# Fourier mixers on folded token tiles, a three-tile MLP entry and a new order of the first loads

### Which function is being tuned?

```python
def fourier_mixer(h, w_out, b_out):
    b, L, D = h.shape
    hg = h.astype(jnp.float32).reshape(b, L, N_FGROUPS, D // N_FGROUPS)   # 4 groups of 256 channels
    f = jnp.fft.fft2(hg, axes=(1, 3), norm="ortho").real
    return f.reshape(b, L, D).astype(h.dtype) @ w_out + b_out

def sq_relu_mlp(h, w1, w2):
    return jnp.square(jax.nn.relu(h @ w1)) @ w2                            # 1024 -> 4096 -> 1024
```

### What does the change do?

- In the Fourier layers the token tile t and the tile half a sequence away are multiplied in one PSUM accumulation: with the same table for their sum, with a negated channel table (`ncsd`) for their difference. Even output positions come from the sums, odd ones from the differences, so each `positions` has four matmuls of 512 columns in place of eight. The first step has two token tiles for each result where it had one.
- Work goes by channel group (`unit(g, s)`, five units for each group) in place of token tile. Cores with five short sequences need other partners, so VectorE copies four token tiles to `hS` at places that a loaded value gives (`swap`).
- Copies to `Y`, sums, and the middle column (taken out of `Y` by GpSimd) follow in a new order; the results are written to every second position. The position tables come through the weight slots.
- Each MLP starts with three output tiles that follow the parts of `hT`; the third goes to the banks `PM`.
- The first loads: the conditioning first, all eight tiles of `x` without waits, then the small tables.

```diff
+PAIRS = ((0, 4), (1, 5), (2, 6), (3, 7), (8, 9))
...
+        def folded(g, s):
+            return Y[:, (0, 4, 1, 5, 8)[s]:(3, 7, 4, 8, 10)[s]:2 if s < 4 else 1, g, :]
+        def outputs_of(view, r):
+            if r < 2:
+                return view[:, r:1024:2]
+            return view[:, 1024:1280].rearrange("p (n two) -> p two n", two=2)
+        def computed(view, r):
+            cols, _, _ = part_of(r)
+            return view[:, cols] if r < 2 else view[:, cols].rearrange("p (two n) -> p two n", two=2)
...
         def sp_program(sp):
+            sp.dma_start(out=condT.rearrange("p k u -> p (k u)"), in_=cond_d).then_inc(S["ld_cond"], tick("ld_cond", by=16))
             sp.dma_start(out=cb, in_=cb_d).then_inc(S["ld_cb"], tick("ld_cb", by=16))
+            for k in range(8):
+                n = "ld_x%d" % k
+                sp.dma_start(out=x[:, k, :], in_=xT_d[k * 128:(k + 1) * 128, :]).then_inc(S[n], tick(n, k, by=16))
             sp.dma_start(out=sm, in_=sm_d).then_inc(S["ld_sm"], tick("ld_sm", by=16))
+            sp.dma_start(out=pair_s, in_=pair_d).then_inc(S["ld_pair"], tick("ld_pair", by=16))
             sp.dma_start(out=rows, in_=rows_d.partition_broadcast(128)).then_inc(S["ld_rows"], tick("ld_rows", by=16))
-            sp.dma_start(out=condT.rearrange("p k u -> p (k u)"), in_=cond_d).then_inc(S["ld_cond"], tick("ld_cond", by=16))
-            for k in range(8):
-                n = "ld_x%d" % (k % 4)
-                if k >= 4:
-                    sp.wait_ge(S[n], 16)
-                sp.dma_start(out=x[:, k, :], in_=xT_d[k * 128:(k + 1) * 128, :]).then_inc(S[n], tick(n, k, by=16))
...
             def dft(i):
                 sp.wait_ge(S["m1"], at("m1", i - 1, 0))
+                sp.dma_start(out=csd_s, in_=csd_d.rearrange("(l p) c -> p l c", p=128)).then_inc(
+                    S["ld_dft0"], tick("ld_dft0", i, by=16))
+                sp.dma_start(out=dB_s.rearrange("p c q k -> p (c q k)"), in_=dftB_d).then_inc(
+                    S["ld_dft1"], tick("ld_dft1", i, by=16))
+                sp.wait_ge(S["h1T"], at("h1T", i - 1, 31))
+                sp.dma_start(out=ncsd_s, in_=ncsd_d.rearrange("(l p) c -> p l c", p=128)).then_inc(
+                    S["ld_dft2"], tick("ld_dft2", i, by=16))
...
+            def middle_columns(i):
+                pool.wait_ge(S["m2"], at("m2", i - 1, 7))
...
+                for g, late in ((0, 0), (1, 0), (2, 0), (0, 1), (1, 1), (3, 0), (2, 1), (3, 1)):
...
+                    t = slice(8, 10) if late else slice(0, 8)
+                    at_ = slice(128 + 32 * g, 129 + 32 * g)
+                    pool.tensor_copy(out=nyq[:, t, 32 * g:32 * g + 1], in_=Y[:, t, g, at_]).then_inc(
+                        S["nyq"], tick("nyq", i, g, late))
+                    pool.wait_ge(S["nyq"], at("nyq", i, g, late))
+                    pool.memset(Y[:, t, g, at_], 0.0).then_inc(S["nyqz"], tick("nyqz", i, g, late))
...
-                    pool.wait_ge(S["ld_dft3"], at("ld_dft3", i, 1, 3))
-                    for pc in range(4):
+                    for m in range(4):
+                        fetch(dftA_d[m])
+                    fetch(fno_w[j, 0])
+                    middle_columns(i)
+                    for pc in range(1, 4):
                         fetch(fno_w[j, pc])
                 for pc in range(16):
                     fetch(w1[i, pc])
-                    if i < 3:
+                    if i < 3 and pc == 1:
+                        ada(i + 1, 0)
+                    if i < 3 and pc:
                         ada(i + 1, pc)
...
+            def first_three(i, wv, wv1):
+                q = nmlp(i)
+                if i % 2 == 0:
+                    pe.wait_ge(S["gcp"], at("gcp", i // 2, 2))
+                for r in range(3):
+                    cols, _, width = part_of(r)
+                    outs = (PA[0][:, cols], PA[1][:, cols], third[r][:, 0:width])
+                    for turn in ((0, 1, 2),) if r < 2 else ((0,), (1,), (2,)):
+                        for k in range(8):
+                            if 0 in turn:
+                                pe.wait_ge(S["hT"], at("hT", q, 8 * r + k))
+                            for o in turn:
+                                if (o, r, k) == (2, 2, 0):
+                                    pe.wait_ge(S["rt3"], at("rt3", i, 0))
+                                w = wv[:, k, o * 128:(o + 1) * 128] if o < 2 else wv1[:, k, 0:128]
+                                ins = mm(outs[o], w, hT[:, k, cols], k == 0, k == 7)
+                        if turn[-1] == 2:
+                            ins.then_inc(S["m1"], tick("m1", i, "third", r))
+                        else:
+                            ins.then_inc(S["m1"], tick("m1", i, turn[0]))
+                    if r == 0:
+                        norm_stats(q, 2)
...
+                n0, wv0 = weights(8, 256)
+                n1, wv1 = weights(8, 256)
+                first_three(i, wv0, wv1)
+                release(n0, "m1", i, 1)
+                pe.wait_ge(S["rt"], at("rt", i, 1))
+                linear(1, wv1, 128, 8, 0, hT, True, True).then_inc(S["m1"], tick("m1", i, 3))
+                release(n1, "m1", i, 3)
+                if i < 3:
+                    pe.wait_ge(S["mods"], at("mods", i, 1))
+                    pe.wait_ge(S["rt3"], at("rt3", i, 2))
+                    ada(i + 1, 0)
+                    ada(i + 1, 1)
+                for pc in range(2, 16):
                     n, wv = weights(8, 256)
+                    for oo in range(2):
                         ft = pc * 2 + oo
+                        pe.wait_ge(S["rt"], at("rt", i, ft - 2 if ft > 4 else 0))
                         linear(ft % 2, wv, oo * 128, 8, 0, hT, True, True).then_inc(S["m1"], tick("m1", i, ft))
...
+                def unit(g, s, members=(0, 1)):
+                    bank = PM[bank_of(g, s)]
+                    pairs = ((0, 2), (0, 2), (1, 3), (1, 3), (4, 4))[s]
+                    odd = ((0, 0), (1, 1), (0, 0), (1, 1), (0, 1))[s]
+                    k0 = 128 - 32 * g
...
+                        for h in range(2):
                             for kt in range(2):
+                                table = ncsd_s if odd[h] and member else csd_s
+                                ins = mm(bank[:, h * 256:(h + 1) * 256].rearrange("p (b c) -> p b c", b=2),
+                                         token_tile(PAIRS[pairs[h]][member], 2 * g + kt),
+                                         table[:, kt, :].rearrange("p (b c) -> p b c", b=2)[:, :, k0:k0 + 128],
+                                         h == 0 and kt == 0 and member == 0, kt == 1 and member == 1)
+                    if 1 in members:
+                        ins.then_inc(S["cdft"], tick("cdft", i, g, s))
+                table = {}
                 def positions(a, lhsT, c, r, rows=128):
+                    if r == 2:
+                        for odd in range(2):
+                            ins = mm(PA[a][0:rows, 1024 + 128 * odd:1152 + 128 * odd], lhsT(8 + odd), dB_s[:, c, odd, :],
+                                     odd == 0, True)
+                        return ins
+                    if (c, r) not in table:
+                        table[c, r] = weights(4, 512)
                     cols, _, _ = part_of(r)
+                    for l in range(4):
+                        ins = mm(PA[a][0:rows, cols], lhsT(4 * r + l), table[c, r][1][:, l, :], l == 0, l == 3)
                     return ins
+                def cosines(g, r):
+                    for n, s in ((("Ya", 2),), (("Yv", 3),), (("Yv" if g % 2 else "Ya", 4),))[r]:
+                        pe.wait_ge(S[n], at(n, i, g, s))
+                    if g:
+                        pe.wait_ge(S["cosa"], at("cosa", i, g - 1, r))
+                    positions(0, lambda lt: Y[:, lt, g, 0:128], 0, r).then_inc(S["cosft"], tick("cosft", i, g, r))
+                def sines(g, r):
+                    pe.wait_ge(S["nyqz"], at("nyqz", i, g, r // 2))
+                    if g == 3 or (g, r) == (2, 2):
+                        pe.wait_ge(S["mida"], at("mida", i, r))
+                    if g:
+                        pe.wait_ge(S["fTv"], at("fTv", i, g - 1, r))
+                    positions(1, lambda lt: Y[:, lt, g, 128:256], 1, r).then_inc(S["ldft"], tick("ldft", i, g, r))
+                    if g == 3 and r < 2:
+                        release(table[1, r][0], "ldft", i, g, r)
+                def middle(r):
+                    pe.wait_ge(S["nyqz"], at("nyqz", i, 3, r // 2))
+                    pe.wait_ge(S["fTv"], at("fTv", i, 1 if r == 2 else 2, r))
+                    positions(1, lambda lt: nyq[:, lt, 0:97], 0, r, 97).then_inc(S["mid"], tick("mid", i, r))
+                    if r < 2:
+                        release(table[0, r][0], "mid", i, r)
+                unit(0, 0, (0,))
+                unit(0, 1, (0,))
+                unit(0, 0, (1,))
+                unit(0, 1, (1,))
+                norm_stats(q, 2)
+                unit(0, 2)
```

(204 more changed lines are left out.)

178 lines of the change are left out of this document (57 added, 121 removed), and 1 row of the table SEMS.

### What does the profiler show before the change?

The page is one execution under the profiler, slowest core; times in us unless marked ns, Lnnn a source line. Parts: engine busy times, 40 slices in busy tenths (PEclk is TensorE's granted clock), DMA queues, the critical chain, the costliest instruction groups (busy, mean ns, idle before and its releaser), DMA issues.

```text
span 2511.0 us, 44781 instructions; the slowest of 8 cores (2496.1 to 2511.0 us)
## 1 busy us (share of the span) xinstructions
PE 2337.0 (93%) x16862; PEld 1297.3 (52%) x16862; DVE 1154.0 (46%) x1549; ACT 1027.4 (41%) x1417; POOL 382.1 (15%) x470
## 2 busy tenths in 40 slices
PE   2899899998999989999999988999999998989998
PEld 1455455554555544555555545555455554545554
DVE  0766288746331145431148726876543114453213
ACT  1766477734220045321046746774242104452101
POOL 1010355300111000111000025541001100000000
PEclk9999899999999999999999998999999999999999
DMA  9483322123666342567743313221356653223333
GB/s 194 75 144 68 76 82 76 61 56 63 118 116 116 68 109 34 96 117 126 142 83 55 56 43 93 78 93 48 59 96 116 117 101 85 50 49 61 59 60 100
DMA packets 71087, 215.87 MB, mean 86 GB/s; under 512 B 7776, under 2 KB 10208, under 8 KB 70880
## 3 DMA queue, kind: packets, MB, share of 16 engines
q0 software_dynamic: 42912, 151.28, 35.4%
q1 hardware_dynamic: 27968, 61.74, 7.3%
HBM read 332.78 MB, written 31.46 MB: 145 GB/s over the span
## 4 chain that ended last, share of the span: by engine, by line
PE 83%; ACT 5%; DVE 5%; issue 4%; DMA 3%; ACTq 0%; DVEq 0%; SPq 0%; POOL 0%; POOLq 0%
PE pa L481 78%; PE pm L481 4%; DMA arena<-xT 2%; DVE arena L1333 2%; DVE arena L1336 2%; ACT arena L1038 1%; ACT arena L1284 1%; ACT arena L1000 1%; DMA arena<-ssd_w_zx 1%; ACT arena L1019 0%; ACT arena L1269 0%; ACT arena L1187 0%; DVE pm L1336 0%; ACT arena L1014 0%; ACT arena L1054 0%
## 5 line engine op out<-in xcount | busy, mean ns | idle before, releaser
L481 PE MATMUL pa<-arena 128*128 128x512 bf16 (+5 forms) x14550 | 2241.6, 314 | 93.5 <-ACT arena L1128 28.0
L481 PEld LDWEIGHTS pa<-arena 128*128 128x128 bf16 (+2 forms) x14550 | 1188.9, 100 | 1061.8 <-issue 248.8
L1336 DVE TENSOR_TENSOR arena<-arena 128x1024 bf16<-128x1024 bf16 (+5 forms) x448 | 401.1, 908 | 440.2 <-ACT arena L1054 368.5
L1333 DVE SCALAR_TENSOR_TENSOR arena<-pa,arena 128x1279 f32<-128x1279 f32 (+3 forms) x164 | 203.5, 1255 | 465.7 <-PE pa L481 435.4
L1054 ACT ACTIVATE arena<-pa 128x1280 f32<-128x1280 f32 x128 | 157.9, 1237 | 392.1 <-PE pa L481 392.1
L1007 ACT ACTIVATE arena<-arena 128x1280 bf16<-128x1280 f32 x56 | 71.0, 1268 | 565.9 <-DVE arena L1333 476.2
L481 PE MATMUL pm<-arena 128*128 128x2 bf16 (+4 forms) x2312 | 201.1, 208 | 71.2 <-DVE pm L1336 22.1
L407 POOL TENSOR_TENSOR arena<-arena 128x512 bf16<-128x512 bf16 x160 | 209.1, 1310 | 309.9 <-PE pm L481 287.3
L1269 ACT ACTIVATE arena<-pa 128x512 bf16<-128x512 f32 x320 | 189.6, 599 | 124.4 <-PE pa L481 119.7
L1336 DVE TENSOR_TENSOR arena<-pa,arena 128x512 bf16<-128x512 f32 (+4 forms) x308 | 185.6, 614 | 107.9 <-PE pa L481 79.0
L1333 DVE SCALAR_TENSOR_TENSOR arena<-arena 128x512 f32<-128x512 f32 (+4 forms) x294 | 186.7, 689 | 76.2 <-ACT arena L1097 29.6
(11 more groups left out here) (44 smaller groups left out, 319.5 us busy)
## 6 DMA issues: line engine op xcount, KB each, us to landing
arena<-mlp_w POOLq DMA_DIRECT2D x128, 512.0 KB, 7.5
arena<-ada_w POOLq DMA_DIRECT2D x96, 512.0 KB, 6.8
st_out<-arena SPq DMA_DIRECT2D x80, 256.0 KB, 2.4
arena<-ssd_w_zx POOLq DMA_DIRECT2D x32, 512.0 KB, 5.8
arena<-xT SPq DMA_DIRECT2D x16, 640.0 KB, 12.8
arena<-ssd_w_out POOLq DMA_DIRECT2D x16, 512.0 KB, 8.9
arena<-dftA SPq DMA_DIRECT2D x16, 512.0 KB, 5.9
x_spill<-arena SPq DMA_DIRECT2D x8, 640.0 KB, 9.0
```

What stands on the lines that cost most here:

```text
L481: return pe.matmul(out, lhsT, rhs, start=start, stop=stop, skip_group_check=True)
L1333: return dve.scalar_tensor_tensor(out=out, in0=in0, scalar=scalar, in1=in1, op0=op0, op1=op1)
L1336: return dve.tensor_tensor(out=out, in0=in0, in1=in1, op=op)
```

### How fast was the old version?

| | before |
|---|---|
| time, median of 3 runs (lowest to highest) | 2512.05 us (2510.99 to 2513.62) |
| the profiled execution: its time / its span | 2512.53 us / 2511.0 us |
| spans of the eight cores | 2496.1 to 2511.0 us |
| busy: TensorE, VectorE, ScalarE, GpSimd | 93%, 46%, 41%, 15% of the span |
| the chain that ended last | TensorE 83%, ScalarE 5%, VectorE 5%, issue 4%, DMA 3% |
| moved by DMA | 215.87 MB |

### Faster or slower?

Run time went down by 1.4%.

The changed kernel takes 2475.41 us (median of 5 runs, the lowest 2473.51 us) against 2512.74 us before (median of 5): 37.3 us less, ratio 0.9858 with a 95% interval of 0.9824 to 0.9892.

The account below looks back on a forecast made before the run. The prediction took TensorE to bound the kernel nearly throughout, but not where the change acts. Gains of 30 us (Fourier layers), 8 us (MLP entries) and 4 us (start) made 42 us, so 2470 us, range 2452 to 2488 us.

Parts of the forecast that it names:

- The work of TensorE falls by 8.5 us in a layer: Fourier layer: halved position matmuls save some 17 us, the doubled channel step adds 8.5 us, so TensorE loses 8.5 us.
- The larger gain is the order: Fourier layer: by channel group, positions start about 903 us, beside VectorE's work; projection near 941 us, 15 us earlier.
- VectorE's list becomes the bound: Fourier layer: roughly 35 us of norm parts, copies, swaps and sums, beside about 33 us on TensorE, sets the length.
- The MLP entry, 2 us each, 8 us: At four MLP entries, a third tile puts 3.4 us of work into TensorE's idle 6.8 of 26 us; 2 us each.
- The first loads, 4 us: At the start, x goes ahead of the small tables, but the transfers share the same engines: 4 us gained.
- That the parts add: Whole kernel: 30 us for two Fourier layers, 8 us for MLP entries and 4 us at the start sum to 42 us.

### Why was the prediction right, and where it was not?

The prediction said 2470 us, 2452 to 2488 us; 2475.41 us were measured. The main cause is the Fourier mixers: alone they take the kernel from 2511.86 to 2482.5 us, and in them it is the halved position matmuls. With the new order held and only the amount of work changed, the second Fourier layer took 98.4 us with the old work, 85.6 us with the positions halved, 90.3 us with the channel step doubled as well; before it took 103.6 us.

- **The work of TensorE falls by 8.5 us in a layer.** Right: in the new order the new amount of work is worth 8.1 us. The halved positions alone are worth 12.8 us of it, and the doubled channel step takes 4.7 us back.
- **The larger gain is the order.** Wrong. This is the step that failed. The forecast called it the larger part, though its own sum leaves it only 6.5 of 15 us in a layer; with the old amount of work in the new order the two layers became 4.5 and 5.2 us shorter, and about half of that is the clock (0.98 for 0.95 in the second layer), not overlap. That run lacks a first piece which the changed kernel multiplies early, so the order can be worth a little more. The layers gave 12.4 and 13.3 us, not 15 us. The forecast let the positions start 4.4 us behind the first channel matmul; they started 8.5 us behind.
- **VectorE's list becomes the bound.** Half right. With each sum of cosines and sines made twice, 7.3 us more on VectorE, a layer grew by 11.3 us, so the list is on the path. But with the position matmuls issued twice, 16.0 us more on TensorE, it grew by 13.2 us, so TensorE is on it too. Between the first positions and the projection the forecast counted 33 us of work for TensorE and 35 us for VectorE; measured were 32.0 and 23.4 us in 35.7 us, so the list was counted too long and TensorE was the fuller of the two. In the changed layer neither engine is full (42.4 and 32.3 of 49.2 us from the first channel matmul to the projection's first eviction): each goes through its own fixed order and waits in turn for the other's bank. The projection was forecast 42.4 us behind the first channel matmul; its first part came at 44.2 us, its second at 47.9 us.
- **The MLP entry, 2 us each, 8 us.** Right within its size: the MLP stages became 1.7, 2.1, 2.0 and 0.4 us shorter in the full change, 6.2 us, and 8.7 us in all when the entry and the loads stood alone.
- **The first loads, 4 us.** Too small: the start became 6.1 us shorter on the median core, 9.0 us on core 7. The reason given, that the transfers share the same engines, bounded the pace (the tiles of `x` came 5.0 us apart before and 5.3 us after, with the DMA busy 0.97 and more of the time), but not the start: the conditioning landed at 3.5 us for 18.9 us, and the first tile was squared 10.6 us sooner. With the small tables behind `x`, 10.9 MB had to move before the norm could start (206 GB/s over 53 us) where it was 12.1 MB (195 GB/s over 62 us). Each DMA engine takes turns between the queues that it has work for, as the Trainium skill says ("DMA: Bandwidth & Descriptors", Queues, rings and completion order); the pace fits that, since eight waiting tiles in place of four did not shorten it, but with the DMA this busy it proves nothing.
- **That the parts add.** The sum took it for granted. Alone, the mixers bring some 29 us and the entry with the loads 20 us, 49 us in all; together they bring 37.3 us, some 12 us less. On the median core of each execution it is 25.4 and 16.4 us alone and 33.0 us together, some 9 us less. Part of that shows in the scan layers, whose code is the same: the second took 524.3 us before, 523.7 us with the entry and the loads alone, 525.1 us with the mixers alone, and 527.4 us with both. There the clock fell in another place: from 1700 to 1745 us core 5 of the changed kernel ran at 0.89, where it was 0.96 before and 0.96 with the mixers alone. It is not simply that both parts are there: with both, and each sum on VectorE made twice, the same layer took 525.2 us. What moves the clock there no run settled; nor is the whole overlap accounted for.

That the total came near is in part luck: an overrated order, underrated loads and a loss in the scan layers that was not foreseen partly cancel, and the time follows the slowest core, which gained 37.3 us where the median core gained 33.0 us.

### What carries over to other kernels?

Where two engines hand single banks to each other in fixed order, count both lists and the hand-overs: work that is added to either can lengthen the stage, here by 13.2 us for 16.0 us on TensorE and by 11.3 us for 7.3 us on VectorE, though neither was full. To tell less work from a better order, run the new order with the old amount of work; here that split a gain of 13.3 us into 8.1 and 5.2 us. At a start that is bound by transfers, put what the first instructions need ahead of the tables that are read later. Do not add gains of separate stages without a margin: here the place of the stretches at the lower clock moved an untouched stage by 3 us from one arrangement to the next.

### What did the runs show that was not expected?

Stages that the change does not touch move with the place where the clock drops to its lower level of 1.2 GHz. By the clock records of the traces, the second scan layer of a typical core spent 13.7 us at that level in the kernel with the entry and the loads alone (523.7 us), 20.5 us in the changed kernel (527.4 us), and 30.7 us in the two with a single tile in the channel step (529.5 and 529.9 us); before, it also spent 20.5 us there and took 524.3 us. So it is not the amount alone that counts. Counted from the layer's start, 17.1 of the 20.5 us before lay 214 us behind it, in a stretch with much idle time: the clock is 0.71 from 1481 to 1510 us on core 5, and TensorE is busy 20.3 of 29 us. In the changed kernel only 10.2 us lay there (0.82), and the other 10.2 us between 446 and 467 us, in a stretch in which TensorE is busy 40 of 45 us. The two fuller windows, core 5 before and after:

```profile
1700.00:1745.00 45.00, 40.25 (x344) 21.79 (x342) 24.05 (x40) 17.76 (x29) 1.64 (x2) 0.96 0.19 54
```
```profile
1700.00:1745.00 45.00, 40.39 (x258) 20.67 (x258) 19.42 (x31) 12.38 (x19) 1.12 (x2) 0.89 0.24 59
```

That a drop in the full stretch costs more than one in the emptier one fits these numbers; no run moved a drop by itself.
